# Weight transfers made of two 4 KB pieces per partition, one from each half of the partition's run

**Profile.** How to read it: one execution, slowest core, us unless ns; L and a number is a source line. 1 busy time by engine, 2 the same in 40 slices (tenths; PEclk the granted TensorE clock), 3 DMA queues, 4 the chain that set the end, 5 groups by cost and what they waited for, 6 DMA issues and landing times.

```text
span 1087.6 us, 12685 instructions; the slowest of 8 cores (1083.4 to 1087.6 us)
## 1 busy us (share of the span) xinstructions
PE 982.1 (90%) x4680; PEld 623.6 (57%) x4680; DVE 745.8 (69%) x953; ACT 617.1 (57%) x828; POOL 101.8 (9%) x117
## 2 busy tenths in 40 slices
PE   4577879999999987989997898999999999999997
PEld 0135555565577554656664565666666666666654
DVE  1334443332378486838778877999999999988875
ACT  1312222112377474747664667888888788766763
POOL 3000010000110262020003200000011000000000
PEclk9758998888889998989999997999999999999999
DMA  9999999999999999999999999999999999999997
GB/s 288 323 348 331 340 341 332 333 310 313 337 332 339 322 328 339 345 327 332 343 338 330 345 338 339 339 339 336 336 340 337 329 343 343 328 343 337 336 338 272
DMA packets 51776, 361.33 MB, mean 332 GB/s; under 512 B 7033, under 2 KB 7299, under 8 KB 8111
## 3 DMA queue, kind: packets, MB, share of 16 engines
q1 hardware_dynamic: 48928, 352.88, 96.0%
q0 software_dynamic: 2784, 7.62, 2.2%
q10 hardware_dynamic: 2, 0.01, 0.0%
HBM read 359.29 MB, written 1.20 MB: 331 GB/s over the span
## 4 chain that ended last, share of the span: by engine, by line
PE 46%; DMA 35%; DVE 13%; ACT 3%; issue 2%; POOL 1%; DVEq 0%; ACTq 0%; POOLq 0%
DMA raw<-in_weights 32%; PE Y L457 9%; DVE wlo L1691 9%; PE Y L459 9%; PE Y L458 9%; DMA bias_cols<-in_b_cols 3%; PE S L700 3%; PE M L700 3%; ACT whi L1291 2%; DVE t L1574 2%; PE S L457 1%; PE S L458 1%; PE S L459 1%; PE Y L716 1%; PE S L716 1%
## 5 line engine op out<-in xcount | busy, mean ns | idle before, releaser
L1691 DVE TENSOR_TENSOR wlo<-raw,whi 128x1024 fp32r<-128x1024 f32 x480 | 585.1, 1261 | 153.7 <-ACT whi L1291 143.9
L1291 ACT CAST whi<-raw 128x1024 fp32r<-128x1024 f32 x480 | 490.1, 1053 | 261.6 <-DMA raw<-in_weights 228.8
L457 PE MATMUL Y<-whi,hMh 128*97 128x512 f32 x672 | 274.3, 408 | 22.8 <-DVE wlo L1691 21.9
L459 PE MATMUL Y<-wlo,hMh 128*97 128x512 f32 x672 | 266.1, 396 | 0.0
L458 PE MATMUL Y<-whi,hMl 128*97 128x512 f32 x672 | 265.7, 395 | 0.0
L457 PEld LDWEIGHTS Y<-whi,hMh 128*97 128x97 f32 x672 | 110.1, 164 | 90.6 <-DVE wlo L1691 48.1
L459 PEld LDWEIGHTS Y<-wlo,hMh 128*97 128x97 f32 x672 | 109.9, 164 | 46.9
L458 PEld LDWEIGHTS Y<-whi,hMl 128*97 128x97 f32 x672 | 110.3, 164 | 41.7 <-issue 1.3
L700 PE MATMUL M<-raw,cZ 128*32 128x512 f32 (+1 forms) x480 | 70.6, 621 | 19.5 <-DMA raw<-in_weights 19.5
L700 PE MATMUL S<-raw,cZ 128*32 128x512 f32 (+1 forms) x352 | 54.0, 659 | 14.1 <-DMA raw<-in_weights 14.0
L955 POOL TENSOR_TENSOR f_sb<-t,t 128x388 f32<-128x388 f32 x11 | 22.7, 2060 | 322.8 <-DVEq L1578 322.8
(11 more groups left out here) (371 smaller groups left out, 1038.8 us busy)
## 6 DMA issues: line engine op xcount, KB each, us to landing
raw<-in_weights SPq DMA_DIRECT2D x336, 1024.0 KB, 17.2
xW<-in_xW POOLq DMA_DIRECT2D x4, 1024.0 KB, 23.8
x<-in_xN POOLq DMA_DIRECT2D x1, 512.0 KB, 9.6
k_s<-in_k_cache POOLq DMA_DIRECT2D x1, 390.0 KB, 11.5
v_s<-in_v_cache POOLq DMA_DIRECT2D x1, 384.0 KB, 15.0
out_y<-mg SPq DMA_DIRECT2D x3, 128.0 KB, 2.3
vn<-in_w_pool_grp POOLq DMA_DIRECT2D x2, 128.0 KB, 7.2
counts<-in_counts POOLq DMA_DIRECT2D x1, 194.0 KB, 16.4
```

The costliest lines, as they stand in the source:

```text
L457: pe.matmul(dst, xh, hi, start=first, stop=False, skip_group_check=True)
L459: return pe.matmul(dst, xh, lo, start=False, stop=last, skip_group_check=True)
L1291: act.copy(whi[m % HI], raw[n % RAW]).then_inc(w_hi, 1)
L1691: dve.tensor_tensor(wlo[n % RAW], raw[n % RAW], whi[m % HI], ALU.subtract).then_inc(w_lo, 1)
```

**Starting point.**

- median of three runs: 1092.56 us
- the profiled execution: 1089.41 us, span of its slowest core 1087.6 us
- spans of the 8 cores: 1083.4 to 1087.6 us
- TensorE busy: 982.1 us (90%)
- VectorE busy: 745.8 us (69%)
- ScalarE busy: 617.1 us (57%)
- moved by the slowest core: 361.33 MB in 51776 packets, mean 332 GB/s

**Reference program.**

```python
mod = (silu(c) @ w_ada + b_ada).reshape(nb, 6, 1, 2048)
h = rms_norm(x, norm_g[0]) * (1 + mod[:, 1]) + mod[:, 0]
q, k, v, p, gb, gc, hc, gl = split(h @ w_in, SPLITS)
br_c = dilated_attention(q, k, v, bias) @ w_attn_br
br_a = (pool(p) @ w_pool_grp * pool_scale) @ w_pool_br
br_b = (gb * causal_dwconv(gc * hc, conv_w)) @ w_conv_br
gates = sigmoid(gl.reshape(nb, t, 3, 2048))
merged = gates[:, :, 0] * br_a + gates[:, :, 1] * br_b + gates[:, :, 2] * br_c
x = x + mod[:, 2] * rms_norm(merged @ w_o, norm_g[1])
h2 = rms_norm(x, norm_g[2]) * (1 + mod[:, 4]) + mod[:, 3]
uc = causal_dwconv(h2 @ w_up, ffn_conv_w)           # w_up: 2048 x 11264
f = (gelu(uc[..., :5632]) * uc[..., 5632:]) @ w_down
x = x + mod[:, 5] * rms_norm(f, norm_g[3])
```

**Change tried.** The host writes the even chunks of a partition's row one behind the other in its first half and the odd chunks in its second half. Transfer m takes chunk 2m from the first half and chunk 2m + 1 from the second, so that its pieces are two runs of 4 KB for each partition, 336 x 4096 bytes apart, where it was one run of 8 KB. They land in the same places of SBUF, and the padding stays.

```diff
@@ lay_out_weights
     rows = np.zeros((P, NCH * CW + PITCH), np.float32)
-    rows[:, :NCH * CW].reshape(P, NCH, CW)[:] = chunks.transpose(1, 0, 2)
+    rows[:, :NCH * CW].reshape(P, 2, NCH // 2, CW)[:] = chunks.reshape(NCH // 2, 2, P, CW).transpose(2, 1, 0, 3)
     return rows
@@ sync_program
             if 2 * m >= RAW:
                 sp.wait_ge(w_used, 2 * m - RAW + 2)
-            pair = a["weights"][:, 2 * m * CW:(2 * m + 2) * CW].rearrange("p (i n) -> p i n", i=2)
+            pair = a["weights"][:, 0:NCH * CW].rearrange("p (i n) -> p i n", i=2)[:, :, m * CW:(m + 1) * CW]
             sp.dma_start(raw2[slot], pair).then_inc(raw_in[slot], 16)
```

**Outcome.** Run time went up by 2.6%.

The changed kernel takes 1119.7 us in the median of six runs (1118.93 to 1128.74), the kernel before 1093.23 us in six runs (1090.3 to 1097.37). The ratio is 1.026, its 95% interval 1.0227 to 1.0294, so 26.5 us were added. The profiled execution has a span of 1117.2 us on its slowest core (1113.3 to 1117.2 us over the eight).

What follows compares the result with a forecast made beforehand. The weight stream was taken to bound the kernel, with the DMA engines busy 0.99 of the time from 700 to 900 us. The forecast was 1092.6 + 3.5, 1096 us, range 1079 to 1125.

Steps and rivals of the forecast that it cites:

- a slower stream reaches the end almost one for one: Weight stream, DMA engines 0.99 busy from 700 to 900 us: slowing it lengthens the kernel almost equally; VectorE leaves about 6%.
- the bytes stay and only the pieces double: Weight transfers: the same 352 MB in 336 transfers, but 86,016 pieces of 4 KB in place of 43,008 of 8 KB.
- The bound of 13 ns a packet, 35 us in all: Weight queue: at most 13 ns for each of 43,008 more packets over 16 engines, from whole-run rates of both queues.
- more packets cost nothing and the bytes alone set the time: Queues between 20 and 40 us: software queue 46.8 us a MB at 200 packets, weights 47.9 at 137.
- a tenth of the bound: Weight queue: the added cost taken for the extra packets, 3.5 us out of at most 35 us.
- The rival: Weight reads from new memory places: 343 GB/s for 338, 15 us less, 1078 us, or as much worse, 1108; faster 0.22.

**Why the direction was right and the size wrong.**

The main cause is a fixed time of about 10 ns that a DMA engine spends on each separate piece, paid in full because the DMA engines set the pace of the whole kernel. Two pieces of 4 KB in place of one of 8 KB make 43,008 pieces more, 2,688 for each of 16 engines, and the kernel went from 1093.23 to 1119.7 us: 26.5 x 16 / 43,008 = 9.9 ns for each. On another occasion, on one chip where the kernel before took 1089.03 us, three variants gave nearly the same price. With the weights read from memory exactly as before and only their landing place in SBUF cut in two, the kernel took 1112.06 us, 8.6 ns for each added piece. With two pieces of 4 KB only 8 KB apart in memory it took 1114.84 us, 9.6 ns. With four pieces of 2 KB it took 1170.87 us, 10.1 ns.

The forecast was 1096 us, in a range of 1079 to 1125, with a chance of 0.45 for slower. The 1119.7 us lie within the range, but the sum behind the forecast had 3.5 us for what took 26.5.

- **That a slower stream reaches the end almost one for one: right.** The stream fell from 338 to 329 GB/s between 700 and 900 us, by a factor of 1.027, and the kernel grew by a factor of 1.026; with four pieces of 2 KB both factors were 1.08. Weights hold 35% of the chain that ended last, where it was 32%, and ScalarE's wait for them rose from 228.8 to 261.9 us.
- **That the bytes stay and only the pieces double: right.** The weight queue moved 352.88 MB in 91,936 packets in place of 48,928, and VectorE was busy 745.6 us as before (745.8).
- **The bound of 13 ns a packet, 35 us in all: a bound that held, and near the answer in part by luck.** It was taken from the software queue, whose MB took 50.2 engine-us at 365 packets a MB beside 47.3 at 139. The share behind the 50.2 is printed as 2.2%, and anything from 2.15% to 2.25% would give 8 to 18 ns. The reason for calling it too high, that the software queue has many very small packets, did not hold: 1,154 of its 2,784 packets are of 4 bytes, and their median is 9 ns each, the very cost of a piece. Undisturbed packets of 8, 4 and 2 KB take 309, 159 and 84 ns, which is 75 ns for each 2 KB and 9 ns for each packet; the means give 2 x 198.5 - 386.4 = 10.6 ns.
- **That more packets cost nothing and the bytes alone set the time, and so a tenth of the bound: wrong.** This is the step that failed; 3.5 us were forecast and 26.5 came. It rested on one stretch of 20 us in which the software queue, with more packets a MB, took 46.8 us a MB beside 47.9. That was core 7; on core 3 of the same execution it was 49.9 beside 46.2, and on six of the eight cores the software queue cost more than the weights. After the change the same untouched queue took 48.4 in that stretch. Such a stretch moves by more than the effect looked for, yet it was preferred to the same comparison over the whole 1087 us, which said 13 ns. What the runs showed in its place is a fixed cost of 9 to 10 ns for each piece that nothing hides: with eight cores streaming, the time on top of the undisturbed one was 73 to 79 ns for 8 KB, whether in one, two or four pieces.
- **The rival, that the new places in memory are read better or worse by some 15 us: not seen.** With pieces of 8 KB taken alternately from the two halves the kernel took 1088.38 us, ratio 1.0 (0.999 to 1.001) against the kernel before. With two pieces of 4 KB only 8 KB apart it took 1114.84 us, ratio 1.0235 (1.0215 to 1.0255), near the 1.026 (1.0227 to 1.0294) of pieces 1.38 MB apart. A few microseconds between these two remain that the runs can't assign.

The Trainium skill, page "DMA: Bandwidth & Descriptors", section "Why small descriptors are slow (HBM only)", names a fixed overhead of about 3 cycles a packet beside one cycle for 32 B. By that an 8 KB packet would take 256 + 3 cycles and an estimate of the added cost is 3 / 259 = 1.2%, some 13 us; the trace agrees that the cost is fixed, but has 9 of 309 ns, 2.9%, and it is the measurement that the 26.5 us bear out.

**What to carry to other kernels.**

When the DMA engines are busy all the time, count pieces as well as bytes: here each contiguous piece cost about 10 ns of one of 16 engines, so doubling 43,008 pieces cost 2.2% to 2.6%, and pieces of 2 KB 7.5%, while where the pieces lay made no difference that was measured. A piece is contiguous only if it is so on both sides; splitting only the landing place in SBUF cost 2.25%, nearly as much as splitting the source (2.35% and 2.6%). Take the price of a packet from the shortest durations of single packets of two sizes, and not from the rates of a short stretch on one core; here the trace of the kernel before already held packets of 8 KB, 4 KB and 4 bytes, at 309, 159 and 9 ns.

**What the runs showed of the hardware.**

The cost of a piece isn't hidden although the engines run below their undisturbed rate. An undisturbed 8 KB packet takes 309 ns, which over 16 engines is 16 x 8192 / 309 = 424 GB/s, far above the 338 GB/s that each of the eight streaming cores gets; even so each added piece lowers the rate (338 or 339, 329 to 333 and 314 GB/s for pieces of 8, 4 and 2 KB between 700 and 900 us).

The Trainium skill, page "HBM Reference", section "Specifications (TRN2)", puts a core that streams alone at about 425 GB/s, bounded by its 16 DMA engines, and each of a pair that streams at about 358. The 424 GB/s worked out from undisturbed packets is near the first, though no run here has a core that streams alone, and the 338 GB/s measured lies below the second. By a rule that the smaller of two such limits alone sets the rate, pieces of 4 KB, at 16 x 4096 / 159 = 412 GB/s undisturbed, would have cost nothing; in the runs they cost 2.2% to 2.6%, the fixed time of a piece being added to the rest.
